# Gate rows by a transpose and a spread through DRAM, feed-forward sums closed by their last product, and an output block loaded in two halves

### Which function is being tuned?

```python
# x: 256 x 1024 f32. A first block (windowed and latent attention, 16 experts) comes ahead of this.
def adaln_params(c, w, b):
    mod = jax.nn.silu(c) @ w + b
    shift, scale, gate = jnp.split(mod, 3, axis=-1)
    return shift[:, None, :], scale[:, None, :], gate[:, None, :]

def second_block(x, c, ...):
    h = x
    for i in range(DEPTH_2):                      # 2: an S5 mixer, then forgetting attention (fox)
        shift, scale, gate = adaln_params(c, ada_w[i, 0], ada_b[i, 0])
        hn = modulate(h, norm_g[i, 0], shift, scale)
        if i % N_MIXERS == 0:
            m = s5_mixer(hn, ...)                 # y = gelu(scan); y = y * sigmoid(y @ w_glu); y @ w_out
        else:
            m = fox_mixer(hn, ...)
        h = (h + gate * m).astype(x.dtype)
        shift, scale, gate = adaln_params(c, ada_w[i, 1], ada_b[i, 1])
        hn = modulate(h, norm_g[i, 1], shift, scale)
        f = conv_ffn(hn, ...)                     # D_FF = 2816
        h = (h + gate * f).astype(x.dtype)
    return rmsnorm(h, final_g)
```

### Which lines change?

The gates are no longer made by `gate_rows`. One transpose turns the gate columns (of layer 0; of layers 1 and 2 together; of layer 3) into rows in PSUM, ScalarE copies them to SBUF and writes them to a DRAM tensor, and a later DMA on ScalarE's queue reads 1024 values from there to all 128 partitions. TensorE no longer waits for the gate copies. The zero matmuls that closed the feed-forward sums are gone: the last product of each bank carries the stop flag and the signal. The load of S5 output block 1 is two DMAs of 1 MB with a semaphore for the first, so that ScalarE can begin its first half when that has landed.

```diff
@@ -247,6 +247,7 @@
     sums_dram = nc.dram_tensor("forget_sums", [FH, T], F32).ap()
+    gate_dram = nc.dram_tensor("gate_rows", [LAYERS * 24, P], F32).ap()
@@ -502,8 +503,11 @@
             name = APART[n]
-            act.wait_ge(filled_sem[slot_of[name]], filled_at(*name))
             for half in halves:
+                if name == ("s5", 5) and half == 0:
+                    act.wait_ge(S("half_filled"), 32)
+                else:
+                    act.wait_ge(filled_sem[slot_of[name]], filled_at(*name))
                 a = slice(half * SLOT // 2, (half + 1) * SLOT // 2)
...
@@ -673,7 +677,13 @@
                 elif name == "s5":
-                    load(begin(name, i), SLOT, block((s5_in, s5_glu, s5_out)[i // 2], i % 2))
+                    src = block((s5_in, s5_glu, s5_out)[i // 2], i % 2)
+                    if i == 5:
+                        s = begin(name, i)
+                        sp.dma_start(ring[:, s, 0:SLOT // 2], src[:, 0:SLOT // 2]).then_inc(S("half_filled"), 16)
+                        sp.dma_start(ring[:, s, SLOT // 2:], src[:, SLOT // 2:]).then_inc(filled_sem[s], 16)
+                    else:
+                        load(begin(name, i), SLOT, src)
                 elif name == "up0":
@@ -788,12 +798,12 @@
-            def gate_rows(layer, banks):
-
-                for c in range(NC):
-                    last = mm(ps[:, banks[c // 4], (c % 4) * P:(c % 4) * P + P],
-                              mod[:, layer, 16 + c:17 + c].to_broadcast([P, P]), ident, True, True)
-                last.then_inc(S("gate_mm"), 1)
+            def gate_turn(a, b, ready, bank):
+
+                pe.wait_ge(S("mod_ready"), ready)
+                m0, m1 = 24 * a + 16, 24 * b
+                pe.transpose(ps[0:m1 - m0, bank, 0:P], mod[:, :, :].rearrange("p l m -> p (l m)")[:, m0:m1], ident
+                             ).then_inc(S("line_mm"), 1)
...
@@ -1354,6 +1364,7 @@
             ada_turn(2)
+            gate_turn(0, 1, 1, 6)
             bu(1)
@@ -1373,15 +1384,13 @@
             glu(1, 0)
-            pe.wait_ge(S("mod_ready"), 1)
-            pe.wait_ge(S("ada_kept"), 5)
-            gate_rows(0, (6, 7))
             pe.wait_ge(S("y_low"), 2)
             glu(0, 1)
+            gate_turn(1, 3, 2, 6)
             glu(1, 1)
...
-            pe.wait_ge(S("gate_copied"), 1)
+            pe.wait_ge(S("ada_kept"), 5)
             for t in range(NT):
@@ -1443,22 +1452,19 @@
                         n, t = (i4 % 2, i4 // 2) if closing else (i4 // 2, i4 % 2)
-                        for g, w in ((gh, dh), (gl, dh), (gh, dl)):
+                        for j, (g, w) in enumerate(((gh, dh), (gl, dh), (gh, dl))):
                             last = mm(ps[:, 4 + 2 * n + t, :], g[:, b, t * P:t * P + P],
-                                      w[:, b, BANK * n:BANK * n + BANK], False, False)
-                        if closing and i4 < 3:
-                            closed(4 + 2 * n + t)
-                    last.then_inc(S("down_mm"), 1)
-                    if closing:
-                        closed(7)
-
-                def closed(b):
-
-                    mm(ps[:, b, :], zb[0:1, 0:P], zb[0:1, :], False, True).then_inc(S("ffn_mm"), 1)
+                                      w[:, b, BANK * n:BANK * n + BANK], False, closing and j == 2)
+                        if closing:
+                            last.then_inc(S("ffn_mm"), 1)
+                    if not closing:
+                        last.then_inc(S("down_mm"), 1)
...
                 up(0, 0, True)
-                gate_rows(2 * k + 1, (2, 3))
+                if k:
+
+                    gate_turn(3, 4, 3, 2)
                 with pe.Fori(0, NF // 2 - 1) as i:
@@ -1523,12 +1529,10 @@
             values(0, 0, 0, 0, NC)
-            gate_rows(2, (2, 3))
             values(1, 0, 1, 0, NC)
...
             pe.wait_ge(S("nf_ready"), FH // 2)
-            pe.wait_ge(S("gate_copied"), 3)
@@ -1619,6 +1623,20 @@
                     features_high(k, t, high)
+
+            def gate_written(a, b, bank, n):
+
+                m0, m1 = 24 * a + 16, 24 * b
+                rows_ = K("ones")[0:m1 - m0, :]
+                act.wait_ge(S("line_mm"), 4 + n)
+                own(act.activation(rows_, ps[0:m1 - m0, bank, 0:P], ACT.Copy))
+                act.dma_start(gate_dram[m0:m1, :], rows_).then_inc(S("gate_written"), 16)
+
+            def gate_spread(dst, layer, written):
+
+                act.wait_ge(S("gate_written"), 16 * written)
+                act.dma_start(dst, bass.AP(gate_dram.tensor, (24 * layer + 16) * P, [[0, P], [1, D]])
+                              ).then_inc(S("gate_copied"), 16)
@@ -1926,6 +1944,7 @@
             ada_keep(2)
+            gate_written(0, 1, 6, 1)
@@ -1947,15 +1966,13 @@
             act.activation(XNr[:, 4:8, :], HT[:, 4:8, :], ACT.Copy).then_inc(S("y_high"), 1)
+            gate_spread(GBs, 0, 1)
             apart_high(act, 4)
-            act.wait_ge(S("gate_mm"), 1)
-
-            act.activation(GBs.rearrange("p (b n) -> p b n", b=2), ps[:, 6:8, :], ACT.Copy
-                           ).then_inc(S("gate_copied"), 1)
             for j in range(4):
...
                                ACT.Sigmoid).then_inc(S("glu_sig"), 1)
+            gate_written(1, 3, 6, 2)
             apart_high(act, 5)
@@ -1971,7 +1988,7 @@
                     if not first:
-                        act.wait_ge(S("down_mm"), i * 2 + (NF * k + b - 1))
+                        act.wait_ge(S("down_mm"), i * 2 + ((NF - 1) * k + b - 1))
                     act.activation(dh[:, b, :], ffn_raw("down", k, b), ACT.Copy
@@ -1990,9 +2007,11 @@
                 down_high(0, 0, True)
-                act.wait_ge(S("gate_mm"), layer + 1)
-                act.activation(GB.rearrange("p (b n) -> p b n", b=2), ps[:, 2:4, :], ACT.Copy
-                               ).then_inc(S("gate_copied"), 1)
+                if k:
+
+                    gate_written(3, 4, 2, 3)
+                else:
+                    gate_spread(GB, layer, 2)
@@ -2012,6 +2031,9 @@
                     tiles(i, True)
+                if k:
+
+                    gate_spread(GB, layer, 3)
                 tiles(NF // 2 - 1, False)
@@ -2024,6 +2046,7 @@
             ada_keep(5)
+            gate_spread(GBx, 2, 2)
             for j in range(4):
@@ -2053,9 +2076,6 @@
             apart_high(act, 12)
-            act.wait_ge(S("gate_mm"), 3)
-            act.activation(GBx.rearrange("p (b n) -> p b n", b=2), ps[:, 2:4, :], ACT.Copy
-                           ).then_inc(S("gate_copied"), 1)
             values_copied(1)
@@ -2883,7 +2903,7 @@
                 apart_low(v, 5, half)
-            v.wait_ge(S("gate_copied"), 1)
+            v.wait_ge(S("gate_copied"), 16)
@@ -2947,7 +2967,7 @@
                 tiles(NF // 2 - 1, False)
-                v.wait_ge(S("gate_copied"), layer + 1)
+                v.wait_ge(S("gate_copied"), 16 * (layer + 1))
                 for j in range(4):
@@ -3010,6 +3030,7 @@
             fox_low(7)
+            v.wait_ge(S("gate_copied"), 48)
```

More of the change, by code:

```diff
@@ L624, in _ @@
                         h = NC // 2 * n
-                        sp.dma_start(ring[:, s, 0:h], w_in[:, 0:h]).then_inc(S("w_in_half"), 16)
+                        sp.dma_start(ring[:, s, 0:h], w_in[:, 0:h]).then_inc(S("half_filled"), 16)
                         sp.dma_start(ring[:, s, h:2 * h], w_in[:, h:2 * h]).then_inc(filled_sem[s], 16)
@@ L814, in _ @@
             wz = ring[:, slot_of["w_in", 0], :].rearrange("p (c n) -> p c n", c=NC)
-            pe.wait_ge(S("w_in_half"), 16)
+            pe.wait_ge(S("half_filled"), 16)
             pe.wait_ge(S("ht_act"), 1)
```

### Where does the old version spend its time?

How to read it: one execution, slowest core, us unless ns; L and a number is a source line. 1 busy time by engine, 2 the same in 40 slices (tenths; PEclk the granted TensorE clock), 3 DMA queues, 4 the chain that set the end, 5 groups by cost and what they waited for, 6 DMA issues and landing times.

```text
span 1317.0 us, 23505 instructions
## 1 busy us (share of the span) xinstructions
PE 1245.0 (95%) x9532; PEld 917.4 (70%) x9532; DVE 673.5 (51%) x1206; ACT 461.0 (35%) x747; POOL 170.0 (13%) x271
## 2 busy tenths in 40 slices
PE   9999899999989898988999999999999989999996
PEld 5646564555545554445877889999969767999995
DVE  3677442222111212213486757676675766667675
ACT  5463421110101000002654554444455445443343
POOL 0000115474343032102020000000000000000000
PEclk9999999999999999999999999999999989999999
DMA  9855689999999999999786465455456141555441
GB/s 372 350 222 247 249 371 399 428 428 427 428 428 430 427 429 427 428 429 427 314 348 230 160 272 197 185 191 191 175 193 246 75 160 49 187 189 183 178 179 41
DMA packets 38389, 371.81 MB, mean 282 GB/s; under 512 B 4133, under 2 KB 7742, under 8 KB 14398
## 3 DMA queue, kind: packets, MB, share of 16 engines
q1 hardware_dynamic: 34462, 365.47, 68.6%
q10 hardware_dynamic: 3872, 5.57, 1.2%
HBM read 369.94 MB, written 1.08 MB: 282 GB/s over the span
## 4 chain that ended last, share of the span: by engine, by line
PE 70%; DMA 21%; DVE 5%; ACT 2%; issue 2%; DVEq 0%; SPq 0%; ACTq 0%
PE ps L705 67%; DMA ring<-in_w_up 19%; DMA ring<-in_ada_w 1%; PE ps L936 1%; PE ps L712 1%; DMA ring<-in_fox_out 1%; DMA ring<-in_s_out 1%; DVE X L2810 1%; ACT XH L1644 1%; DMA X<-in_x 0%; PE ps L948 0%; DVE X L2797 0%; DVE ss L2320 0%; DVE XH L2809 0%; PE ps L902 0%
## 5 line engine op out<-in xcount | busy, mean ns | idle before, releaser
L705 PE MATMUL ps<-W_parts 128*128 128x256 f32 (+2 forms) x2672 | 383.8, 305 | 3.9 <-DVE W_parts L2934 2.0
L705 PEld LDWEIGHTS ps<-W_parts 128*128 128x128 f32 x2672 | 356.7, 191 | 28.0 <-issue 4.1
L705 PE MATMUL ps<-ring,W 128*32 128x512 f32 (+2 forms) x1512 | 214.4, 599 | 27.1 <-DMA ring<-in_w_up 11.7
L705 PE MATMUL ps<-W 128*32 128x64 f32 (+7 forms) x1696 | 141.4, 292 | 10.5 <-issue 6.6
L705 PEld LDWEIGHTS ps<-ring,W 128*32 128x32 f32 (+1 forms) x1512 | 56.7, 115 | 132.8 <-issue 88.7
L705 PEld LDWEIGHTS ps<-kc 128*128 128x128 f32 x762 | 97.6, 198 | 48.2 <-issue 48.0
L2778 DVE COPY W<-ps 128x1024 f32<-128x1024 f32 x16 | 19.6, 1224 | 198.9 <-PE ps L705 198.9
L705 PEld LDWEIGHTS ps<-W 128*32 128x32 f32 (+5 forms) x1696 | 85.5, 153 | 49.7 <-issue 36.5
L2892 DVE TENSOR_TENSOR W_parts<-ring,W_parts 128x2048 fp32r<-128x2048 f32 x44 | 100.8, 2291 | 26.2 <-ACT W_parts L1968 26.1
L705 PE MATMUL ps<-kc 128*128 128x128 f32 x762 | 112.2, 291 | 0.0
L705 PE MATMUL ps<-XH_parts,ring_parts 128*128 128x256 f32 x512 | 91.7, 282 | 0.2 <-issue 0.2
(11 more groups left out here) (397 smaller groups left out, 1390.7 us busy)
## 6 DMA issues: line engine op xcount, KB each, us to landing
ring<-in_w_up SPq DMA_DIRECT2D x32, 2048.0 KB, 26.7
ring<-in_w_down SPq DMA_DIRECT2D x32, 2048.0 KB, 24.4
ring<-in_w_gate SPq DMA_DIRECT2D x29, 2048.0 KB, 24.7
ring<-in_ada_w SPq DMA_DIRECT2D x24, 2048.0 KB, 9.4
ring<-in_up SPq DMA_DIRECT2D x44, 1024.0 KB, 5.9
ring<-in_dn SPq DMA_DIRECT2D x44, 512.0 KB, 3.3
ring<-in_fox_in SPq DMA_DIRECT2D x6, 2048.0 KB, 8.3
ring<-in_w_o SPq DMA_DIRECT2D x2, 2048.0 KB, 16.0
```

The source lines that it names most:

```text
L705: return pe.matmul(o, l, r, start=a, stop=z_, skip_group_check=True, **kw)
```

### How long did it take before?

| | before |
|---|---|
| time, median of 3 runs | 1321.09 us (1317.04 to 1321.73) |
| the profiled execution: time, span | 1318.82 us, 1317.0 us |
| TensorE matmul busy | 1245.0 us (95%) |
| VectorE, ScalarE, GpSimd busy | 673.5, 461.0, 170.0 us |
| chain that ended last, by engine | TensorE 70%, DMA 21%, VectorE 5%, ScalarE 2%, issue 2% |
| granted TensorE clock, mean | 0.986 |

### What was expected?

TensorE was taken to bound the kernel where the change acts. Gains and losses of 5.1 - 0.4 + 0.6 + 0.8 = 6.1 us, taken from between the earlier median and the profiled 1318.82 us, gave 1314.0 us, range 1309.5 to 1318.5.

### Faster or slower?

The kernel needs nearly the same time, 0.45% less.

| | before | after |
|---|---|---|
| time, median of 20 runs each | 1318.51 us (1313.69 to 1321.73) | 1313.22 us (1306.75 to 1317.9) |
| ratio, with its 95% interval | | 0.9955 [0.9942, 0.9969] |
| the profiled execution: time, span | 1318.82, 1317.0 us | 1314.34, 1312.6 us |
| TensorE matmul busy | 1245.0 us | 1235.7 us |
| granted TensorE clock, mean | 0.986 | 0.981 |

The account below looks back on a forecast made before the run.

Parts of the forecast that it names:

- A set of gate rows: S5 and both feed-forwards: three sets of gate matmuls leave unbroken TensorE work, 1.70 us each, 5.10 us gained.
- The transposes: Three transposes come into TensorE's queue, estimated at 0.1 to 0.2 us each: 0.4 us lost.
- The fox set: Gate matmuls ahead of the fox attention: removal gives nothing, VectorE's masks end last, TensorE just idles 1.7 us longer.
- The closings: Feed-forwards: closing zero matmuls cost 0.31 us, only the first of four in each is on the path, 0.6 us gained.
- The halves: S5 output: block 1 loaded in halves has its low part ready earlier, so TensorE's 0.82 us wait goes: 0.8 us gained.
- the slack that the forecast gave ScalarE: New copies and DMAs sit on ScalarE and the queues, which were said to have slack there; no cost counted.
- The danger named: Longer idling before fox attention lowers the clock, new writes and spreads delay loads or ScalarE: 1323 us; slower 0.04.

### Why was the prediction right?

It gave 1314.0 us, in 1309.5 to 1318.5, and the kernel took 1313.22 us, a ratio of 0.9955 [0.9942, 0.9969]: 5.9 us gained where the sum said 6.1 us. The sum of the parts is what was confirmed. That the time itself came within 0.8 us is in part luck: the gain was taken from about 1320.1 us, between two figures of three runs, and the median of 20 runs before is 1318.51 us.

**The main cause is TensorE work taken off an unbroken queue.** A set of gate rows is eight f32 matmuls and held TensorE for 1.70 us. Three of the four sets lay where TensorE had no gap. With the gate rows changed alone the kernel ran at 0.9954 [0.9935, 0.9974] of the time before, and inside the trace the three stretches were shorter by 1.55 us (S5, where one transpose comes in), 1.77 us and 1.66 us (feed-forwards 0 and 1): 4.98 us together, where 4.7 us had been forecast for sets and transposes. A set was worth a little more than its 1.70 us: the feed-forward stretch without a transpose gained 1.77 us. With everything else of the change alone the ratio was 0.9988 [0.9969, 1.0007].

**The transposes are cheap, as estimated.** In the chain of waits after, the first takes 0.13 us and the other two push the next product back by 0.11 us each (736.33 to 736.44 for the second), at the low end of the 0.1 to 0.2 us assumed. This is the changed kernel's chain at the second one:

```profile
699.92 36.41 PE ps L715 x516
736.33 0.11 PE ps L805
736.44 22.65 PE ps L715 x120
```

**The fox set gave next to nothing, and the stated reason holds.** The fourth set, ahead of the fox attention, was forecast to be worth nothing, because VectorE's masks end at the same time as ScalarE's copy of the values, so that TensorE would only idle longer. Its idle time there grew from 0.91 to 2.56 us and the attention started 0.14 us earlier, measured from the load issued ahead of it. Put back on TensorE, the set made that start 0.12 us later. With the second of VectorE's two mask additions for each head pair left out the start came 1.67 us earlier, and then the set cost 1.61 us.

**The closings: 0.6 us forecast, 0.64 measured inside the feed-forwards.** These are the zero matmuls that closed the feed-forward sums. With everything but the gate rows changed, each feed-forward was 0.32 us shorter (188.63 to 188.31, and 188.62 to 188.30). Only the first of four counts, since the multiplication and addition that follow on VectorE take 1.33 us for each bank, while TensorE closed a bank every 1.21 us even with the zero matmuls, and without them does so in about 0.7 us (twelve products in 2.96 us). The Trainium skill, page "TensorE: Matmul & The Clock Gate", section "What a matmul computes", says that the matmul instruction itself carries a mark for the last of an accumulation group; the trace agrees that no instruction of its own is wanted for it: VectorE's first gated product starts 1.04 us behind the first of the closing products (1299.01 to 1300.05), where it took 1.36 us before (1303.17 to 1304.53).

**The halves: 0.8 us forecast, 0.88 measured, as the sum of two misses.** The forecast was that loading S5 output block 1 in two halves takes away the 0.82 us for which TensorE waited between the products of block 0 and those of block 1, and that the new copies and DMAs cost nothing, since ScalarE has slack. The stretch of the S5 output went from 17.88 to 17.00 us in the changed kernel, and to 16.80 without the new gate copy on ScalarE. The wait was worth more than 0.82 us: before, the last product of block 0 starts at 747.57 and the first of block 1 at 748.78.

```profile
747.57 0.39 PE L705 MATMUL ps<-ring_parts,W_parts 128*128 128x512 f32 x1
748.78 0.73 PE L705 MATMUL ps<-ring_parts,W_parts 128*128 128x512 f32 x2 [0.82 <-DVE ring_parts L516]
```

These starts are 1.21 us apart, where the products otherwise start every 0.23 us; the idle time in the row is counted from the end of a product that is shown 0.39 us long. The next step takes 0.33 us in place of 0.23 too, so that the wait cost 1.08 us, and all of it is gone (17.88 to 16.80) with closings and halves alone. In the changed kernel 0.2 us of it is still there. ScalarE first copies gate rows (0.25 us) and issues their DMA (0.37 us), so that it begins block 1 1.19 us after the start of its last sigmoid (742.13 to 743.32) and not 0.50 us after it (743.35 to 743.85 without the gate copy). VectorE's first low part then ends at 747.56, and TensorE, which could have gone on at 747.53, starts block 1 at 747.62 and takes 0.34 us to the next product. VectorE, then TensorE in two narrow windows, the first with the last product of block 0 and the first of block 1:

```profile
745.27 2.29 DVE L520 TENSOR_TENSOR ring_parts<-ring,ring_parts 128x2048 fp32r<-128x2048 f32 x1 [0.63 <-ACT ring_parts L512]
...
747.30 0.82 PE L715 MATMUL ps<-ring_parts,W_parts 128*128 128x512 f32 x2
...
747.62 0.50 PE L715 MATMUL ps<-ring_parts,W_parts 128*128 128x512 f32 x1
```

So the slack that the forecast gave ScalarE was missing here, for 0.2 us, and a wait read too small made up for it.

**The danger named was real, and small.** The forecast named as its danger that the longer idle time ahead of the fox attention would make the granted clock fall earlier in that stage. Between the first scores and the next load's issue the clock was 0.88 before and 0.77 after (0.77 with the gate rows alone, 0.88 with the fox set back on TensorE, and 0.88 in the other three executions). It was 0.77 in the two executions in which TensorE had idled 2.6 us ahead of the scores, and 0.88 in the five in which it had idled 0.7 to 0.9 us. The changed kernel, and then the one with the fox set back:

```profile
1037.49:1052.28 14.79, 13.06 (x78) 9.57 (x80) 11.28 (x50) 5.65 (x27) 0.00 (x0) 0.77 0.00 0
```

```profile
1035.62:1050.10 14.48, 12.45 (x78) 9.23 (x80) 11.19 (x49) 6.70 (x28) 0.00 (x0) 0.88 0.00 0
```

The columns are the window, its length, busy time of TensorE, its weight loads, VectorE, ScalarE and GpSimd, then TensorE's granted clock, DMA share and GB/s. The stretch is 0.3 us longer at the lower clock. That is what was lost there, against the 0.14 us that the fox set brought. The same page of the Trainium skill, section "Terms", puts the penalty at the throttled time times one less the granted share; by that, the fall from 0.88 to 0.77 over 14.8 us would be an estimated 1.6 us. The trace shows 0.3 us. The additional low clock falls where TensorE does little: from 1039.80 to 1043.80 it was granted 0.50, its lower level of 1.2 GHz. From the first scores to the next group of them it took 4.24 us after and 4.00 before, and 2.9 us of the 4.24 the chain of waits runs through VectorE and ScalarE (1038.22 to 1041.12); from there to the next load's issue it took 10.55 and 10.49 us. The other half of the danger, that new copies and DMAs delay ScalarE, came true in the 0.2 us of the S5 output.

**The clock also fell at a place that the forecast did not name, and it leaves the worth of the closings open.** Without the zero matmuls TensorE is done earlier at the end of the first feed-forward, and VectorE is not; ahead of the fox layer's first transposes TensorE then waits 2.11 us in place of 0.54. Before the change, in the changed kernel, and with closings and halves alone:

```profile
970.38 1.97 PE L712 MATMUL ps<-kc,W 128*128 128x128 f32 x16 [0.54 <-ACT W L1594]
```

```profile
967.12 1.97 PE L722 MATMUL ps<-kc,W 128*128 128x128 f32 x16 [2.11 <-ACT W L1598]
```

```profile
969.92 3.46 PE L721 MATMUL ps<-kc,W 128*128 128x128 f32 x16 [2.11 <-ACT W L1598]
```

In three of the five executions without zero matmuls the granted clock was 0.76 from there to the first fox product, and the stretch behind the feed-forward took 14.72 to 14.74 us; in the other two, the changed kernel among them, and in both executions with zero matmuls it was 1.00 and 13.39 us. The 1.33 us are twice what the closings gain. Five executions against two don't show that the longer wait is the cause, but the whole times don't show the closings' gain either: with the gate rows alone the ratio was 0.9954, with all of the change 0.9955.

By the distances inside one trace each the parts add up to 6.2 us, without that stretch; the interval of the whole, 4.1 to 7.6 us, holds both that and the forecast, and would not tell them apart. It would not tell either from the gate rows alone.

### What carries over to other kernels?

Work taken from the busiest engine is gained only where that engine has no gap behind it: check for each copy of the work what ends last at the next meeting point, and count the ones with a tie as zero, since three of four equal sets paid here and the fourth did not. A matmul that only spreads a vector over partitions can leave a full TensorE for a transpose and a DMA, if the vector is known early. Price a wait by the starts of the products around it and not by the idle time in its row, and take an engine to have slack only where no other waits for what it does next. For parts of a few tenths of a per cent compare distances between marks inside the traces; the whole time resolved 6 us here, but not 1.9 us. Choose the marks so that they leave no stretch out: one of 13 us, in code that was not edited, held a loss of 1.33 us in three of seven executions.

### What did the runs show of the hardware?

Three terms moved single executions by more than the smaller parts of the change. The first is the granted clock behind the first feed-forward, from TensorE's first fox transposes on. Closings and halves alone, then the changed kernel, after the same wait of 2.11 us:

```profile
969.92:977.00 7.08, 7.08 (x48) 3.98 (x49) 5.31 (x14) 5.77 (x13) 0.00 (x0) 0.76 0.62 260
```

```profile
967.12:972.87 5.75, 5.54 (x48) 2.69 (x49) 4.24 (x12) 5.55 (x13) 0.00 (x0) 1.00 0.75 319
```

The second is the granted clock behind the issue of the load for the fox attention's second output block. With the closings and the halves alone that stretch was granted the full clock and took 47.06 us; before the change it had 0.93 and took 50.15 us (49.90 us at 0.93 after it). The two go together over the seven executions: the three with the low clock behind the feed-forward had 0.96 to 1.00 and 47.06 to 48.69 us here, the other four 0.93 and 49.85 to 50.74 us. Why is not shown. Closings and halves alone, then before:

```profile
1056.16:1103.22 47.06, 43.01 (x281) 32.57 (x279) 31.09 (x83) 23.97 (x61) 0.00 (x0) 1.00 0.32 125
```

```profile
1054.52:1104.67 50.15, 45.87 (x281) 34.65 (x280) 31.32 (x83) 23.95 (x61) 0.00 (x0) 0.93 0.32 117
```

The third is the pace of the 50 us of fox products at the full clock. They took 50.08 us before, 50.93 us after, 50.09 us with the gate rows alone, 50.97 us with closings and halves alone, and 50.09 to 50.12 us in the other three executions: two paces, 1.7% apart, for the same work. The changed kernel and then the gate rows alone, which issue the same work there:

```profile
972.87:1023.80 50.93, 50.93 (x410) 48.78 (x410) 25.50 (x21) 24.56 (x21) 0.00 (x0) 1.00 0.60 218
```

```profile
972.33:1022.42 50.09, 50.09 (x409) 47.94 (x410) 25.60 (x21) 24.10 (x21) 0.00 (x0) 1.00 0.62 225
```

The granted clock is 1.00 in both, and the cause stays open. Both paces also occur within one execution: in the second `glu` block of the changed kernel three products took 0.36 us up to the transpose at 736.17 and 0.35 us behind it. The slower pace cost 0.85 us, which is why the fox stage of the one profiled execution after the change looks as if it had lost 0.8 us.
